# Two partial-sum buffers for the modulation inside the input projection of a bidirectional RWKV-7 / mLSTM / MoE step

**Trace summary.** One profiled execution on the slowest core, in us unless ns is written; L12 is line 12 of the kernel. 1 busy time (PEld: TensorE's weight loads), 2 busy tenths in 40 slices (PEclk: granted clock), 3 DMA queues, 4 the chain that ended last, 5 costly groups with the idle time before them and its releaser, 6 DMA issues. The chain is left out here.

```text
span 2651.8 us, 55433 instructions
## 1 busy us (share of the span) xinstructions
PE 2176.7 (82%) x24113; PEld 1756.8 (66%) x24113; DVE 1041.8 (39%) x2184; ACT 648.2 (24%) x1475; POOL 311.3 (12%) x358
## 2 busy tenths in 40 slices
PE   8878888888747769879779699689999379999950
PEld 8767777768746559759679499235455268887840
DVE  1555444234866264364454644431133200001036
ACT  2301111136544233333423423110011011111111
POOL 0000000004500111111111110311100300000011
PEclk9989888888978769779789799889999589999985
DMA  5222223213212200000000000023221089999954
GB/s 223 80 80 84 94 102 103 103 38 126 83 52 92 88 1 4 32 2 4 32 3 4 31 4 4 18 103 111 89 70 66 16 309 353 355 361 355 353 192 175
DMA packets 80573, 291.45 MB, mean 110 GB/s; under 512 B 7608, under 2 KB 36208, under 8 KB 68848
## 3 DMA queue, kind: packets, MB, share of 16 engines
q1 hardware_dynamic: 47184, 211.32, 21.9%
q0 software_dynamic: 11504, 42.00, 4.5%
q10 hardware_dynamic: 21680, 35.13, 3.9%
HBM read 237.05 MB, written 51.36 MB: 109 GB/s over the span
## 5 line engine op out<-in xcount | busy, mean ns | idle before, releaser
L2373 PEld LDWEIGHTS f_pab<-f_xt,f_w 128*128 128x128 f32 x2240 | 257.9, 193 | 17.4 <-issue 17.4
L2373 PE MATMUL f_pab<-f_xt,f_w 128*128 128x128 f32 x2240 | 258.2, 276 | 0.8 <-ACT f_xt L2403 0.8
L306 PE MATMUL b_ps<-b_h_hi,b_w_lo 128*128 128x512 f32 (+1 forms) x672 | 248.4, 370 | 9.6 <-DVE b_h_lo L378 8.3
L306 PE MATMUL b_ps<-b_h_lo,b_w_hi 128*128 128x512 f32 (+1 forms) x672 | 246.4, 367 | 0.0
L306 PE MATMUL b_ps<-b_h_hi,b_w_hi 128*128 128x512 f32 (+1 forms) x672 | 245.6, 365 | 0.0
L306 PEld LDWEIGHTS b_ps<-b_h_hi,b_w_lo 128*128 128x128 f32 x672 | 136.3, 203 | 27.4 <-issue 10.1
L306 PEld LDWEIGHTS b_ps<-b_h_lo,b_w_hi 128*128 128x128 f32 x672 | 136.3, 203 | 17.3
L306 PEld LDWEIGHTS b_ps<-b_h_hi,b_w_hi 128*128 128x128 f32 x672 | 135.8, 202 | 18.0
L1724 DVE TENSOR_TENSOR q_zz<-d_two_i,q_pn 128x128 f32<-128x128 f32 x400 | 99.9, 283 | 108.7 <-PE q_pn L1592 108.3
L1965 PE MATMUL e_pp<-y,e_wp 128*128 128x512 f32 (+1 forms) x384 | 137.7, 521 | 0.0
L2388 PE MATMUL f_po<-f_w,f_act 128*128 128x512 f32 x280 | 129.0, 603 | 3.8 <-issue 1.0
(11 more groups left out here) (365 smaller groups left out, 4371.2 us busy)
## 6 DMA issues: line engine op xcount, KB each, us to landing
f_w<-in_w SPq DMA_DIRECT2D x35, 2048.0 KB, 9.4
f_w<-in_w SPq DMA_DIRECT2D x35, 1024.0 KB, 9.8
ys_scratch<-f_out ACTq DMA_DIRECT2D x35, 512.0 KB, 8.8
b_wmod<-in_w_mod ACTq DMA_DIRECT2D x16, 1024.0 KB, 6.0
w_first<-in_w_in SPq DMA_DIRECT2D x14, 1024.0 KB, 4.7
sig_scratch<-b_stage POOLq DMA_DIRECT2D x20, 640.0 KB, 3.2
c_bc<-row_scratch SPq DMA_DIRECT2D x20, 512.0 KB, 3.8
a_wmod<-in_w_mod SPq DMA_DIRECT2D x4, 2048.0 KB, 14.7
```

The costliest lines, as they stand in the source:

```text
L306: mm = pe.matmul(ps[j % 2][:, n, 0:width], rounded(wt[:, j // 2, k, (j % 2) * P:(j % 2 + 1) * P]), rounded(ht[:, k, first:first + width]), ...
L2373: mm = pe.matmul(pab[:, b, w, f * P:(f + 1) * P], w13[:, b, w, k, f * P:(f + 1) * P], xt[:, b, k], start=(k == 0), stop=(k == KD - 1))
```

**Old kernel.**

- median of 3 runs: 2654.4 us (2652.66 to 2655.66)
- the profiled execution: 2653.55 us
- its span, first to last instruction: 2651.8 us
- stage B, from its first matmul to the first work of the next stage: 83.30 to 571.57 us
- TensorE busy over the span: 82%

**Reference program.**

```python
mod_ctx = silu(c_ctx)[None, :] @ w_mod + b_mod      # w_mod: 1024 x 6144
mod_lat = silu(c) @ w_mod + b_mod
shift1, scale1, gate1, shift2, scale2, gate2 = split(mod, 6)
h = rmsnorm(x, norm1_g) * (1 + scale1) + shift1
xa, ub, o_pre, ga, gb = split(h @ w_in)             # w_in: 1024 x 3584
...                                                 # RWKV-7 scan, mLSTM, merge gates sigmoid(ga), sigmoid(gb)
x = x + gate1 * (merged @ w_out)
h = rmsnorm(x, norm2_g) * (1 + scale2) + shift2
x = x + gate2 * hier_moe(h)
```

**Change tried.**

`partial` becomes two buffers: part n is written to and summed from half `n % 2`. `make_part(n)` no longer waits for n sums but, from n = 2 on, for n - 1 of them, that is for the sum of part n - 2, which read the same half. No instruction is added, taken away or moved on any engine; in VectorE's list part 1 loses its wait on the sums, and the wait counts of the later parts are lower by one. `wmod` stays a single buffer, and TensorE's waits stay as they were. `partial` takes 2 KB more of each partition; it is the last SBUF tensor that the stage allocates.

```diff
-        partial = ctx.enter_context(nc.sbuf_tensor("b_partial", [P, 2, 256], F32))
+        partial = ctx.enter_context(nc.sbuf_tensor("b_partial", [P, 2, 2, 256], F32))
...
-            def sum_part(n):
+            def sum_part(n, half):
                 pe.wait_ge(mod_term, n * TERMS + TERMS)
                 for j in range(2):
                     for s in range(2):
-                        mm = pe.matmul(c.pm[:, bass.ds(n * 2 + (4 * MOD_FIRST + j), 1), s:s + 1], partial[:, s, j * P:(j + 1) * P],
+                        mm = pe.matmul(c.pm[:, bass.ds(n * 2 + (4 * MOD_FIRST + j), 1), s:s + 1], partial[:, half, s, j * P:(j + 1) * P],
                                        c.ones[:, 0:1], start=True, stop=True)
...
                 if f in (3, 5, 7):
-                    sum_part(f - 3)
-                    sum_part(f - 2)
+                    sum_part(f - 3, 0)
+                    sum_part(f - 2, 1)
...
-                sum_part(i * 2 + 6)
-                sum_part(i * 2 + 7)
+                sum_part(i * 2 + 6, 0)
+                sum_part(i * 2 + 7, 1)
...
             def make_part(n):
                 dve.wait_ge(mod_in, n * 16 + 16)
-                wait_reuse(dve, mod_summed, n)
+                half = n % 2
+                if n >= 2:
+                    dve.wait_ge(mod_summed, n - 1)
                 for k in range(KD):
                     for s in range(2):
                         if k == 0:
-                            term = dve.tensor_scalar(partial[:, s], wmod[:, k], c.cs[:, k, s:s + 1], None, ALU.mult)
+                            term = dve.tensor_scalar(partial[:, half, s], wmod[:, k], c.cs[:, k, s:s + 1], None, ALU.mult)
                         else:
                             if s == 0:
                                 dve.wait_ge(mod_term, n * TERMS + 2 * k)
-                            term = dve.scalar_tensor_tensor(partial[:, s], wmod[:, k], c.cs[:, k, s:s + 1], partial[:, s], ALU.mult, ALU.add)
+                            term = dve.scalar_tensor_tensor(partial[:, half, s], wmod[:, k], c.cs[:, k, s:s + 1], partial[:, half, s], ALU.mult, ALU.add)
```

**Forecast.** TensorE was taken to bind stage B once its eight standstills go. Gains of 30.65 us (first three pairs), 44.70 (four loop turns) and 5.10 (tail), together 80.4, gave 2573 us, range 2564 to 2584.

**Effect.** New time over old: 0.9706, so faster.

The changed kernel takes 2577.19 us (median of 4 runs, 2572.59 to 2579.59), the kernel before beside it 2655.03 us. The ratio is 0.9706, 95% interval 0.9689 to 0.9722. That is 77.8 us less; 80.4 were forecast, and the time lies inside the range of 2564 to 2584. The profiled execution took 2577.65 us with a span of 2575.9 us.

What follows compares the result with a forecast made beforehand.

Steps and rivals of the forecast that it cites:

- The bound and the mechanism: Stage B: all eight standstills of TensorE at the pairs of sums go, and TensorE's own work binds.
- Projects and sums: Stage B from the first sum to the last project: gains of 30.65 and 44.70 us, 75.35 together.
- a warm pair of sums: Even and odd sum back to back on TensorE without a standstill: 0.95 us each, 1.90 us in all.
- the first three pairs: Pairs of sums before stage B's loop: 105.25 us shrink to 74.60, a gain of 30.65 us.
- the four turns: Loop turns of stage B, 287.40 to 560.18: 68.195 us each become 57.02, a gain of 44.70 us.
- What is late next: Stage B after the change: nothing else becomes late; ScalarE's load waits come free earlier, with the parts.
- the margin of 4 us: First pair in stage B: part 1 ends at 137.7, the odd sum starts at 141.76, 4.1 us to spare.
- the tail: Last project to next stage: 11.39 us before, 6.3 after, decided by the last sigmoid store; a gain of 5.1 us.
- leaving the stage takes 0.81 us: End of stage B: 571.57 less the gain instruction's end at 570.76, added after the last store lands.
- the rival of a clock that falls at the sums: Stage B: the clock falls at every pair even without a standstill; gain 61.8 us, time 2591.7, or 2598; chance 0.05.
- The slower rival: Stage B's projects from f4 on: TensorE without pauses gets less clock; at 0.75 the time is 2683 us; chance 0.02.
- The rule of the Trainium skill: Frequent short idling between matmul groups, with PSUM buffers used in turn, can move the clock up and down; result 2591.7.

Runs made afterwards that it cites:

- the narrow fill: Kernel before the change, with 30 one-column matmuls added behind each even sum to fill TensorE's standstill: 2675.46 us, ratio 1.0079.

**Why the prediction was right.**

*The bound and the mechanism* held: TensorE binds stage B, each pair of sums cost it a wait of 7.3 us and a slow restart, and the weaker wait took away both. Running the second buffer without the weaker wait, and the one buffer with another order of the sums, shows that it is the order of writer and readers on TensorE's path, and not the memory.

*The sum.* Projects and sums: forecast 75.35 us, measured 76.1. The rest of the difference is a warm pair of sums: a turn of 56.91 us is four projects of 13.78 and 1.79 us, not the 1.90 put in, and 0.11 us seven times is 0.77. By the trace of the changed kernel the first three pairs gained 31.0 us (30.65 forecast) and the four turns 45.1 (44.70). *What is late next:* nothing, as said; the margin of 4 us came out at 3.9 with the parts of double length, whose three waits of 22.9 us had been put at 23.8.

*The mis-sized term* is the tail: 3.2 us of gain instead of 5.1. The step "leaving the stage takes 0.81 us" read the way out from VectorE's last instruction, which ends the stage in the kernel before. After the change GpSimd's store ends it: 5.91 us from issue to the next stage, of which this store's landing is 3.2. What follows the landing is then some 2.7 us, not 0.81. A way out of the stage that was read on one engine was put in for another; which part of GpSimd's way costs the 2.7 us stays open.

*Durations under load:* loads of `b_wmod` took 6.5 us in the median, up to 10.0, instead of 6.0 and 7.1; the margins took it. In the first three pairs, where they are smallest, VectorE waited 5.91, 5.92 and 6.08 us for its load.

*Right with a wrong reason:* the rival of a clock that falls at the sums was refused by the 54 us of two-column matmuls at 1.00. The lengths of those matmuls show the lower level; the row says nothing in favour of the forecast, and one-column matmuls alone do see the clock fall, as the narrow fill shows. What holds is only that a pair is over in 1.7 us and that at all of them the clock stayed at 1.00, which the stretch of 343.30 us shows and the 250 ns of the sums' matmuls bear out. The chance of 0.05 for that rival was too low for what the rows of before could tell.

*The slower rival* (less clock without pauses) did not occur: 343.30 us at 1.00. The rule of the Trainium skill that was weighed ("TensorE: Matmul & The Clock Gate", "A second HAM failure mode: psum-queue depth-cycling") does not show in this use of two PSUM buffers, by the same stretch.

**What to carry to other kernels.**

Where a strictly ordered engine reads a buffer twice in a row and another engine has to write between the two reads, the write is on the path however idle the writer is; a second buffer takes it off, and so does moving the first read one long operation earlier, at no cost in memory. Before the gain is counted, ask what the last wait of the stage will be afterwards and on which engine it stands. And check a granted clock against the lengths of the instructions before it carries an argument.

**What the runs showed of the hardware.**

TensorE, busy without a gap in one-column f32 matmuls from 299.29 us on, went from a granted clock of 1.00 (up to 303.00) to 0.50 (from 305.00). A matmul of that kind was recorded with 250 ns at the upper level of 2.4 GHz and 352 ns at the lower one of 1.2 GHz, its weight load with 192 and 333 ns. The column of the granted clock read 1.00 in stage A while the transposes went from 421 to 273 ns. A slow restart in these projects cost between 1.2 us (28.90 for 27.66) and 2.7 us (68.30 for 65.64). The same 640 KB store took 5.91 us from issue to the next stage on GpSimd's queue, with 3.2 to its landing, and 4.26 us on SyncE's, with 2.9.
